# Reordering rotary, value-copy and weight-split work around two attention stages of a transformer block

### What is the reference?

```python
def reference(x, mem, positions, ...):
    h = rmsnorm(x, norm_mix_g)                       # x (1, 512, 2048) f32
    q_a, k_a, v_a, q_b, k_b, v_b = split(h @ w_in)
    q_a, k_a = rope(q_a, positions), rope(k_a, positions)   # 16 and 4 heads of 64
    o_a = swa_sink_attention(q_a, k_a, v_a, sinks)   # chunks of 64, window of 2 chunks
    o_b = stick_breaking_attention(q_b, k_b, v_b)
    y_a, y_b = o_a @ w_branch_a, o_b @ w_branch_b
    gates = sigmoid(h @ w_gate + b_gate)
    x = x + (gates_a * y_a + gates_b * y_b) @ w_out
    x = x + memory_cross_attention(rmsnorm(x), rmsnorm(mem), w_xq, w_xkv, w_xo)  # 4 heads of 128, 256 tokens
    x = x + swiglu(rmsnorm(x), w_gu, w_down)
    return rmsnorm(x, final_norm_g)
```

### What does the change do?

Five things move, and no operation is added or removed. (1) The order of rotation swaps q4 and k1, rope(5) moves from ahead of the step loop into step 0, and rope(6) from step 0 into step 1. (2) In the step loop the ropes are called after `swa_prob` instead of before it. (3) The value transposes go to the two halves `ps[0]`, `ps[1]` of the PSUM tile instead of `swa_z(1)`, `swa_z(2)`; the wait for their copies stands once before `swa_scores(0)` instead of before `swa_scores(1)` and `(2)`; the copies stand before rope(2), with a weight split on either side of rope(2). (4) In cross-attention ScalarE runs two of the eight splits ahead of `x_exp(0)` behind it. (5) VectorE runs `x_max(0)` before two splits instead of after.

```diff
--- before.py
+++ after.py
@@ -94,9 +94,9 @@
 SWA_STEPS = 2 * DUOS
 SHIFTED = QT - 1
 FILL_FIRST, FILLED = 3, (0, 2)
-ROPED_IN = {0: (6,), 1: (7,), 2: (8,), 3: (9,)}
-
-ROPED = ("k0", "q0", "q1", "q2", "q3", "k1", "q4", "q5", "q6", "q7")
+ROPED_IN = {0: (5,), 1: (6, 7), 2: (8,), 3: (9,)}
+
+ROPED = ("k0", "q0", "q1", "q2", "q3", "q4", "k1", "q5", "q6", "q7")
 
 
 ROPED_FOR = tuple(max(ROPED.index(f"q{2 * d + 1}"), ROPED.index(f"k{2 * d // 4}")) + 1 for d in range(DUOS))
@@ -1114,7 +1114,7 @@
             std(2, ps[0], rstd, S)
             units(2)
             std(3, ps[1], mem_stat, NM)
-            units(8)
+            units(6)
 
             def x_exp(h):
                 act.wait_ge(max_ready, swa.at(1 + h))
@@ -1137,7 +1137,7 @@
                 hd.add()
 
             x_exp(0)
-            units(6)
+            units(8)
             x_pt(0)
             units(2)
             for h in range(1, XH - 1):
@@ -1689,14 +1689,15 @@
             rope(0)
             units()
             rope(1)
-            rope(2)
             for n in range(2):
                 dve.wait_ge(tr_done, tr.at(1))
                 nc.vector.tensor_copy(va[:, :, P * n:P * (n + 1)],
-                                      swa_z(n + 1)[:, 0:P * (QT + SHIFTED)].rearrange("p (a b) -> p a b", b=P))\
+                                      ps[n][:, 0:P * (QT + SHIFTED)].rearrange("p (a b) -> p a b", b=P))\
                     .then_inc(va_ready, 1)
                 tr.add()
-            units(2)
+            units()
+            rope(2)
+            units()
             swa_max(0)
             swa_max(1)
             units()
@@ -1708,18 +1709,17 @@
             swa_prob(1)
             units()
             rope(4)
-            rope(5)
             for half_step in range(SWA_STEPS):
                 units()
                 if half_step + 2 < SWA_STEPS:
                     swa_max(half_step + 2)
                 swa_o(half_step)
-                for n in ROPED_IN.get(half_step, ()):
-                    rope(n)
                 if half_step in FILLED:
                     units()
                 if half_step + 2 < SWA_STEPS:
                     swa_prob(half_step + 2)
+                for n in ROPED_IN.get(half_step, ()):
+                    rope(n)
             swa.n, hd.n = SWA_STEPS, SWA_STEPS
             unit.n, out_no.n = U_BA, A_BA
 
@@ -1822,8 +1822,8 @@
                                         ALU.subtract).then_inc(ps_free, 1)
                 hd.add()
 
+            x_max(0)
             units(2)
-            x_max(0)
             kv_out(vt[:, 0:NM])
             x_prob(0)
             units(2)
@@ -2259,8 +2259,6 @@
 
                 if h % 2 == 0:
                     pe.wait_ge(qa_ready, ROPED_FOR[h // 2])
-                if h in (1, 2):
-                    pe.wait_ge(va_ready, h)
                 if h > 2:
                     pe.wait_ge(ps_free, 2 + 2 * PAIRS + h - 2)
                 for b in range(4):
@@ -2310,10 +2308,11 @@
             starts = [P * b for b in range(QT)] + [P * b + CHUNK for b in range(SHIFTED)]
             for n in range(2):
                 for b, at in enumerate(starts):
-                    last = nc.tensor.transpose(swa_z(n + 1)[:, P * b:P * (b + 1)], va_t[n][:, at:at + P], ident[:])
+                    last = nc.tensor.transpose(ps[n][:, P * b:P * (b + 1)], va_t[n][:, at:at + P], ident[:])
                 last.then_inc(tr_done, 1)
                 tr.add()
             filler()
+            pe.wait_ge(va_ready, 2)
             swa_scores(0)
             swa_scores(1)
             filler(2)
```

### What did one profiled run look like?

One profiled execution on the slowest core, in us unless ns is written; L12 is line 12 of the kernel. 1 busy time (PEld: TensorE's weight loads), 2 busy tenths in 40 slices (PEclk: granted clock), 3 DMA queues, 4 the chain that ended last, 5 costly groups with the idle time before them and its releaser, 6 DMA issues.

```text
span 2697.8 us, 35479 instructions
## 1 busy us (share of the span) xinstructions
PE 2662.3 (99%) x14030; PEld 2260.9 (84%) x14030; DVE 1934.0 (72%) x1996; ACT 1061.1 (39%) x1121; POOL 1120.2 (42%) x938
## 2 busy tenths in 40 slices
PE   9999999999999999999999999999999999999997
PEld 7888888888888888897888888888888888888886
DVE  6676667777687773674777777787776777778776
ACT  6455453333346442343733333333333332223224
POOL 0211238677720003510377676676667621212120
PEclk9999999999999999999999999999999999999999
DMA  6222223434473362242443433334334364343432
GB/s 236 93 83 76 94 94 131 142 125 136 138 222 130 125 249 95 93 141 72 139 148 126 142 131 133 127 116 140 134 132 137 131 241 143 139 162 125 155 132 79
DMA packets 152756, 363.43 MB, mean 135 GB/s; under 512 B 12081, under 2 KB 79665, under 8 KB 151985
## 3 DMA queue, kind: packets, MB, share of 16 engines
q1 hardware_dynamic: 138992, 316.71, 35.3%
q10 hardware_dynamic: 11072, 35.98, 3.4%
q0 software_dynamic: 2560, 8.91, 0.9%
HBM read 317.52 MB, written 44.04 MB: 134 GB/s over the span
## 4 chain that ended last, share of the span: by engine, by line
PE 88%; DVE 6%; DMA 1%; POOL 1%; ACT 1%; issue 1%; SPq 0%; ACTq 0%; DVEq 0%
PE ps L2230 22%; PE ps L2233 11%; PE acc L2063 9%; PE acc L2065 9%; PE acc L2064 9%; PE acc L2083 6%; PE acc L2084 6%; PE acc L2085 6%; PE acc L2230 4%; PE acc L2233 2%; DVE w_lo L1498 1%; DVE cu L1518 1%; DVE cu L1517 1%; DMA x_tokens<-x_n 1%; DVE cg L1517 1%
## 5 line engine op out<-in xcount | busy, mean ns | idle before, releaser
L1315 DVE TENSOR_TENSOR w_lo<-raw,w_hi 128x1024 fp32r<-128x1024 f32 x248 | 380.9, 1541 | 125.6 <-ACT w_hi L787 125.1
L2230 PE MATMUL ps<-t_both,w_hi 128*128 128x512 f32 x1320 | 414.8, 396 | 0.9 <-DVE cg L1518 0.9
L787 ACT ACTIVATE w_hi<-raw 128x1024 fp32r<-128x1024 f32 x248 | 259.7, 1054 | 336.7 <-PE acc L2085 200.6
L2063 PE MATMUL acc<-act_both,w_hi 128*128 128x512 f32 (+1 forms) x1024 | 390.8, 382 | 0.7 <-DVE sq_sum L1794 0.5
L2065 PE MATMUL acc<-act_both,w_lo 128*128 128x512 f32 (+1 forms) x1024 | 385.4, 376 | 0.0
L2064 PE MATMUL acc<-act_both,w_hi 128*128 128x512 f32 (+1 forms) x1024 | 385.0, 376 | 0.0
L2233 PEld LDWEIGHTS ps<-t_both,w_lo 128*128 128x128 f32 x1320 | 248.0, 188 | 58.6
L696 POOL TENSOR_TENSOR raw<-raw 128x256 f32<-128x256 f32 x124 | 123.5, 996 | 378.1 <-DMA raw<-w_stream 378.1
L1498 DVE TENSOR_TENSOR w_lo<-raw,w_hi 128x1792 fp32r<-128x1792 f32 x83 | 183.9, 2216 | 115.4 <-ACT w_hi L943 114.0
L2083 PE MATMUL acc<-act_both,w_hi 128*128 128x512 f32 x672 | 263.6, 392 | 2.8 <-DVE x L1757 2.4
L2084 PE MATMUL acc<-act_both,w_hi 128*128 128x512 f32 x672 | 262.3, 390 | 0.0
(11 more groups left out here) (318 smaller groups left out, 5451.4 us busy)
## 6 DMA issues: line engine op xcount, KB each, us to landing
raw<-w_stream SPq DMA_DIRECT2D x372, 512.0 KB, 3.6
over<-w_stream SPq DMA_DIRECT2D x124, 512.0 KB, 4.5
gate_t<-cg ACTq DMA_DIRECT2D x22, 512.0 KB, 2.7
over<-gate_t SPq DMA_DIRECT2D x22, 512.0 KB, 5.5
up_t<-cu ACTq DMA_DIRECT2D x20, 512.0 KB, 2.6
over<-up_t SPq DMA_DIRECT2D x20, 512.0 KB, 6.3
x<-x_t SPq DMA_DIRECT2D x16, 512.0 KB, 8.9
gate_pair<-h_t POOLq DMA_DIRECT2D x12, 512.0 KB, 4.6
```

What stands on the lines that cost most here:

```text
L787: nc.scalar.activation(w_hi[:, s, :], raw[:, s, :], ACT.Copy).then_inc(hi_done, 1)
L1315: nc.vector.tensor_tensor(w_lo[:, s, :], raw[:, s, :], f(w_hi[:, s, :]), ALU.subtract)\
L2063: nc.tensor.matmul(dst, wh, ah, start=start and k == 0, stop=False)
L2230: nc.tensor.matmul(dst, hi[:, w_block, P * j:P * (j + 1)], src[:, :, ks.start + 2 * c + j, toks], start=c == 0 and j == 0, stop=False)
```

### How long did it take before?

| what | value |
|---|---|
| time, median of 3 (lowest to highest) | 2699.39 us (2698.87 to 2699.97) |
| the profiled execution: time, span | 2699.39 us, 2697.8 us |
| TensorE matmul busy | 2662.3 us (99%) |
| TensorE weight load busy | 2260.9 us (84%) |
| VectorE busy | 1934.0 us (72%) |
| ScalarE busy | 1061.1 us (39%) |
| GpSimd busy | 1120.2 us (42%) |
| granted TensorE clock | 0.998 of full speed |
| one rope call on VectorE, three passes of 128x512 at 0.69 us each | 2.05 us from start to start of the next work |
| normalisation in swa_prob | 0.16, 0.20 and 1.22 us |
| weight split, low part (VectorE) | 1.22 us |
| weight split, high part (ScalarE) | 1.05 us |
| TensorE waits in the swa stage, 780 to 900 us | 0.4 us for pr |
| start of the transposes of x_turn(0) | 1219.85 us |

### What happened to the run time?

The kernel now needs 0.58% more time.

| | before | after |
|---|---|---|
| time, median of 6 on the same chip (lowest to highest) | 2698.68 us (2698.18 to 2699.97) | 2714.98 us (2713.17 to 2715.38) |
| ratio of after to before, 95% interval | | 1.0058 [1.0046, 1.0072] |
| span of the profiled execution | 2697.8 us | 2715.1 us |
| TensorE matmul busy | 2662.3 us | 2668.3 us |
| TensorE not busy | 35.5 us | 46.8 us |

The kernel became 16.3 us slower. TensorE's idle time grew by 11.3 us in the trace, and its busy time by 6.0 us, although it runs the same 14030 matmuls. Both numbers have to be explained. (The profiled execution of the kernel after took 2716.75 us and is not among the six; it is 1.8 us longer than their median.)

What follows compares the result with a forecast made beforehand. TensorE, busy 2662.3 of 2697.8 us, was taken to set the end, so each wait counts: 1.0 + 4.5 + 2.4 + 2.8 = 10.7 us, less a few tenths, giving 2709.8 us, between 2706 and 2712.5 (slower 90%).

Steps and rivals of the forecast that it cites:

- four idle times of TensorE: Predicted TensorE waits in windowed attention and cross-attention: 1.0, 4.5, 2.4 and 2.8 us, summed to 10.7 us.
- the first term: Before swa_scores(0): value copies and one weight split ahead of rope(2) end it near 801.7, cost 1.0 us.
- A rope behind the value copies and a weight split holds up the first scores: rope(2) ends near 801.7, while swa_scores(0), which needs it, started at 800.6; cost 1.0 us.
- Two ropes behind the probabilities hold up the scores of step 4 in the windowed attention: Loop step 1: ropes k1 and q5 leave q5 ready at 848.35; swa_scores(4) started at 843.8; cost 4.5 us.
- One rope behind the probabilities holds up the scores of step 6: Loop step 3: probabilities and one rope end at 869.0; swa_scores(6) started at 866.6; cost 2.4 us.
- Two weight splits behind the exponentials of head 0 in cross-attention: The unit TensorE needs at 1204.2 gets its low part only by 1207.0; cost 2.8 us.
- Nothing is given back later: After the stalls, later work of TensorE has no idle time to return them.
- The few tenths that the prediction took off: Removable TensorE waits in these stretches: 0.2 us for a weight split, 0.4 us for the last probabilities.

### Why was the prediction wrong in size: the stalls were found, the clock behind them was missed?

The prediction said slower, by 10.7 us less a few tenths, to 2709.8 us with 2712.5 as the upper end; measured were 2714.98 us, 16.3 us over the 2698.68 us of the kernel before on the same chip. The direction and the places were right. The step that failed is the form of the sum: it added up four idle times of TensorE and took the work behind each of them to run at its old speed. That left out 4.9 us of halved clock. A smaller miss is the first term, 1.0 us, which measured 1.46.

- **A rope behind the value copies and a weight split holds up the first scores: 1.0 us said.** The start moved by 1.46 us, and the wait itself was 1.61. VectorE was 0.3 us later than in the kernel before when it reached the copies; the wait varied between 0.66 and 1.61 us from trace to trace. With rope(2) put ahead of the copies again, the first scores started 1.71 us earlier and waited for nothing.
- **Two ropes behind the probabilities hold up the scores of step 4 in the windowed attention: 4.5 us said, 4.58 measured.** VectorE now waits 1.63 us for the exponentials although it has ropes to do that need no exponential, and TensorE, which needs those ropes, arrives meanwhile.
- **One rope behind the probabilities holds up the scores of step 6: 2.4 us said, 2.53 measured.** With the ropes of the loop put ahead of the probabilities again, this wait was gone, that before the scores of step 4 was 1.35 us, and the kernel took 2705.88 us. The 1.35 us come with the second rope that the change moved into step 1, which that run kept.
- **Two weight splits behind the exponentials of head 0 in cross-attention: 2.8 us said, 2.82 measured.** With this part alone undone the kernel took 2710.60 us, 4.4 us less than with the whole change (the kernel before differed by 0.3 us between the two chips). A term of 2.8 us alone doesn't give that. Up to the transposes of head 0 the stretch was back to 20.22 us, from 24.78 with the whole change and 20.20 before.
- **Nothing is given back later: right.** From the scores of step 7 to the first scores of cross-attention TensorE took 324.29 us against 324.28, and from the transposes of head 0 to the last values 54.12 against 54.12. The few tenths that the prediction took off did not come: the wait of 0.4 us for the last probabilities is still there, and the 0.2 us wait for a weight split lies at 32 us in the kernel before, far from the change.
- **What the sum left out: the granted clock.** Behind the waits of 4.5, 2.5 and 2.8 us the granted clock was 0.50, 1.2 GHz instead of 2.4, for 3 us or a little more each, and the work there took 1.6, 1.6 and 1.8 us longer. That is 4.9 us, and 11.4 + 4.9 is the measured 16.3 (to a tenth partly by luck, as the six times spread over 2.2 us). Behind the wait of 1.6 us, and behind the one of 1.35 us in the run with the ropes ahead of the probabilities, the clock stayed at 1.00. Filling the three long waits with 39 useless matmuls left the time at which VectorE delivered as it was (the scores of step 4 still started 4.58 us late against the first scores) and kept the clock at 1.00: the trace became 4.79 us shorter up to the end of cross-attention, and the kernel took 2708.56 us. So it is TensorE's idleness, and not what it waited for, that slows the work behind.

So the main cause of the loss is that TensorE, at 99% busy, was made to wait four times for VectorE, 11.4 us in all (8.6 us of it listed as waits for ropes, 2.8 for a weight split), and the rest is the halved clock that three of these waits brought on.

The Trainium skill, "TensorE: Matmul & The Clock Gate", section "What's actually happening", says that the array runs at 1.2 GHz after an idle time and at 2.4 GHz after sustained activity. The traces agree: the granted clock was 0.50 behind the waits of 2.5, 2.8 and 4.5 us, and 1.00 again 3 to 5 us after TensorE had resumed.

The missing term could have been estimated before the change was built. The kernel before has one wait of 2.44 us in the down projection, far from the change, and the same thing happens behind it. Its timeline, and its windows:

```profile
2212.13 0.47 PE L2083 MATMUL acc<-act_both,w_hi 128*128 128x512 f32 x1 [2.44 <-DVE x L1757]
...
2215.27 0.63 PE L2084 MATMUL acc<-act_both,w_hi 128*128 128x512 f32 x1
2215.70 0.63 PE L2085 MATMUL acc<-act_both,w_lo 128*128 128x512 f32 x1
```

```profile
2212.00:2215.00 3.00, 2.87 (x10) 0.76 1.03 412
2215.00:2216.00 1.00, 1.00 (x4) 0.50 0.50 197
2216.00:2217.00 1.00, 1.00 (x4) 0.50 0.00 0
```

The clock fell 1.4 us after TensorE had resumed, and matmuls then followed each other at 0.43 us instead of 0.23. Eight of them at 0.2 us more are 1.6 us. With that for each of the three waits of 2.4 us and more, the forecast of 10.7 us would have become 15.5, as an estimate.

One such wait is a thin ground for a rule, though. The same wait in the down projection varies from trace to trace, and its length alone does not say what the clock does. In the run with cross-attention's part undone it was 2.37 us and the clock stayed at 1.00 (the row of the timeline, then two windows):

```profile
2224.46 0.47 PE L2083 MATMUL acc<-act_both,w_hi 128*128 128x512 f32 x1 [2.37 <-DVE x L1757]
2224.40:2227.40 3.00, 2.94 (x13) 1.00 1.02 408
2227.40:2230.00 2.60, 2.60 (x14) 1.00 0.17 68
```

In the run with the three long waits filled it was 2.10 us, shorter, and the clock fell to 0.50 behind it (the row and one window):

```profile
2222.00 0.47 PE L2083 MATMUL acc<-act_both,w_hi 128*128 128x512 f32 x1 [2.10 <-DVE x L1757]
2223.00:2226.00 3.00, 3.00 (x8) 0.50 0.83 329
```

### What carries over to other kernels?

Where TensorE is busy almost throughout, price a new stall as its length plus what the halved clock costs behind it, and look for waits of similar length in the trace before, with the granted clock of the stretch behind them, to learn that price. Give it a range (here 1.6 to 2.3 us behind waits of 2.5 us and more, and between nothing and about 1.6 us behind waits of 2.1 to 2.4 us). In an engine's fixed order, work that waits for another engine (here the probabilities, which wait for the exponentials) belongs behind work that is ready and that the bottleneck needs sooner (here the ropes). A stall that can't be removed can be made cheaper with useless matmuls into PSUM that is about to be written anew: here they gave back the clock part, 4.8 us up to the end of cross-attention.

### What did the hardware show beyond that?

- The clock part of the same stall is not constant. The wait of 4.5 us before the scores of step 4 was equal in three kernels (4.52, 4.52 and 4.53 us). The work from those scores to the next transposes took 1.6 us more than before with the whole change, 2.0 with rope(2) put ahead of the value copies again, and 2.3 with cross-attention's part undone. With the whole change the clock fell about 0.4 us behind the end of the wait; in the other two it was at 0.50 already at TensorE's first matmul, and it came back about 4 and 5 us later. Why it differs is open.
- The length of a wait alone does not tell whether the clock falls. It was at 0.50 behind waits of 2.10, 2.44 and 2.47 us and stayed at 1.00 behind one of 2.37 us, and behind 1.61, 1.35 and shorter ones before the scores. So the 1.6 us of clock for a wait between 2 and 2.5 us is a likely price and not a certain one; why one wait brings it and the next does not is open.
- The slow stretch need not touch the wait. Behind the wait of 2.44 us in the kernel before, TensorE worked 1.4 us at full clock before the clock fell.
